# A recurrent branch woven into the attention stage of a decoder layer, in steps of eleven

**Trace summary.** The page is one execution under the profiler, slowest core; times in us unless marked ns, Lnnn a source line. Parts: engine busy times, 40 slices in busy tenths (PEclk is TensorE's granted clock), DMA queues, the critical chain, the costliest instruction groups (busy, mean ns, idle before and its releaser), DMA issues.

```text
span 4632.6 us, 55460 instructions; the slowest of 8 cores (4540.7 to 4632.6 us)
## 1 busy us (share of the span) xinstructions
PE 3132.2 (68%) x17104; PEld 1512.1 (33%) x17104; DVE 1928.5 (42%) x3606; ACT 1620.5 (35%) x2822; POOL 982.3 (21%) x997
## 2 busy tenths in 40 slices
PE   5600333333322699888998989864899898888973
PEld 5300111111101344444444434442444444443431
DVE  2200444444436334333343113484555555444548
ACT  4200444444442345444455321231333333332310
POOL 0100333333320000000000000033444444333433
PEclk8755666666666889999899579977999999999865
DMA  8699993443354999999999021325876888889348
GB/s 284 152 115 109 110 111 72 80 82 72 73 98 59 115 114 114 113 114 114 114 113 114 1 64 44 124 99 164 311 263 245 272 290 284 298 276 276 111 151 312
DMA packets 251564, 698.09 MB, mean 151 GB/s; under 512 B 109008, under 2 KB 113536, under 8 KB 233680
## 3 DMA queue, kind: packets, MB, share of 16 engines
q0 software_dynamic: 155456, 560.87, 61.2%
q1 hardware_dynamic: 93520, 125.29, 8.2%
q10 hardware_dynamic: 2304, 8.39, 0.4%
HBM read 1294.67 MB, written 295.70 MB: 343 GB/s over the span
## 4 chain that ended last, share of the span: by engine, by line
PE 51%; DMA 13%; DVE 11%; issue 7%; another core or an unknown queue 6%; POOL 5%; ACT 5%; SPq 0%; POOLq 0%; DVEq 0%; ACTq 0%
PE pb L1536 11%; PE pb L1561 6%; DMA arena<-wd_scr,arena 6%; PE pb L775 4%; PE pb L751 4%; PE pb L748 3%; PE pb L795 3%; DMA arena<-wu_scr,arena 3%; PE pbt L805 3%; PE pb L1051 2%; PE pbt L820 2%; DVE arena L514 2%; DMA arena<-x_all 2%; POOL arena L564 2%
## 5 line engine op out<-in xcount | busy, mean ns | idle before, releaser
L1536 PE MATMUL pb<-arena 128*128 128x512 bf16 x3072 | 727.8, 392 | 71.0 <-DMA arena<-wu_scr,arena 71.0
L1614 DVE TENSOR_TENSOR arena<-pb,arena 128x512 f32<-128x512 f32 x384 | 245.7, 680 | 632.2 <-PE pb L1536 580.6
L1536 PEld LDWEIGHTS pb<-arena 128*128 128x128 bf16 x3072 | 303.0, 100 | 440.9 <-issue 150.5
L863 ACT ACTIVATE arena<-pb 128x512 bf16<-128x512 f32 (+3 forms) x640 | 343.2, 560 | 270.5 <-PE pb L751 209.4
L1561 PE MATMUL pb<-arena 128*128 128x512 bf16 x1536 | 375.1, 401 | 59.4 <-DMA arena<-wd_scr,arena 52.9
L383 PE MATMUL pb<-arena 128*128 128x512 bf16 x384 | 147.7, 554 | 327.3 <-DVE arena L472 297.0
L1481 POOL DMA_INDIRECT arena<-wu_scr,arena x192 | 189.8, 989 | 417.4 <-PE pbt L1523 319.0
L394 PE MATMUL pb<-arena 128*128 128x512 bf16 x48 | 26.3, 548 | 365.8 <-POOL arena L549 365.8
L775 PE MATMUL pb<-arena 128*128 128x129 bf16 x2368 | 268.3, 240 | 0.0
L748 PE MATMUL pb<-arena 128*128 128x512 bf16 (+3 forms) x642 | 264.4, 412 | 5.6 <-DVE arena L983 5.6
L172 POOL DMA_DIRECT2D wu_scr<-w_up x64 | 46.6, 737 | 966.7 <-DMA wu_scr<-w_up 530.4
(11 more groups left out here) (307 smaller groups left out, 5641.0 us busy)
## 6 DMA issues: line engine op xcount, KB each, us to landing
wu_scr<-w_up POOLq DMA_DIRECT2D x64, 2048.0 KB, 76.7
wd_scr<-w_down POOLq DMA_DIRECT2D x32, 2048.0 KB, 77.3
yall_scr<-arena SPq DMA_DIRECT2D x96, 512.0 KB
arena<-ada_w POOLq DMA_DIRECT2D x12, 2048.0 KB, 15.2
arena<-x_all SPq DMA_DIRECT2D x48, 512.0 KB, 9.7
arena<-win_scr SPq DMA_DIRECT2D x40, 256.0 KB, 37.3
x_scr<-arena SPq DMA_DIRECT2D x16, 512.0 KB, 2.8
arena<-x_scr SPq DMA_DIRECT2D x16, 512.0 KB
```

The costliest lines, as they stand in the source:

```text
L863: e.activation(out=pT[n % 4][:, 0:nq], in_=S[n % 3][:, 0:nq], func=AF.Exp, scale=SCALE).then_inc(*A.tick("exp", n))
L1536: m = e.matmul(UP[h][s][:, :], lhsT=xeT[b][:, half * 4 + k, :], rhs=wup[half][b][:, k, s * D + h * 512:s * D + (h + 1) * 512], start=(half ...
L1614: e.tensor_tensor(out=dst, in0=UP[h][s][:, :], in1=bias[b][:, c0:c0 + 512], op=ALU.add).then_inc(*V.tick("gl"[s] + str(h), u))
```

**Starting point.**

- time of the kernel before, median of 3 runs: 4760.91 us (4633.59 to 4849.14)
- time of the profiled execution: 4634.24 us
- its span, slowest core: 4632.6 us (cores 4540.7 to 4632.6)
- granted clock of the cores: 0.801 to 0.822
- busy share: PE 68%, DVE 42%, ACT 35%, POOL 21%
- chain that ended last: PE 51%, DMA 13%, DVE 11%, issue 7%, POOL 5%, ACT 5%

**Computes.**

```python
def reference(x, c, positions, ...):
    mod = silu(c) @ ada_w + ada_b                         # sh1, sc1, g1, sh2, sc2, g2
    h = rms_norm(x, norm1_g) * (1 + sc1) + sh1
    xr, gr, q, k, v, gl = split(h @ w_in)                 # 7 blocks of 1024 columns
    y_rnn = recurrent_branch(xr, gr, ...)                 # conv of width 4, two gates, linear scan, gelu(gr)
    y_att = moba_attention(rope(rms_norm(q)), rope(rms_norm(k)), v)   # 8 heads of 128, own block + top 3 of 16
    z = einsum('bsgi,gid->bsgd', stack([y_rnn, y_att]), w_branch)
    x = x + g1 * (sum(sigmoid(gl + b_gate) * z) @ w_out)
    h2 = rms_norm(x, norm2_g) * (1 + sc2) + sh2
    return x + g2 * moe_ffn(h2, ...)                      # top 4 of 32 experts
```

**Modification.** The recurrent and the table stages are gone. In attention, `recurrent(n)` runs in every step on PE, ACT, DVE and GpSimd; piece r starts its first part at step 11 r - 76, and its parts follow at fixed distances. All its matmuls use one PSUM bank, taken from the scores, which keep two. There are two buffer sets, and channels are done one after the other. Results of both branches go to memory in pieces of 512 tokens, and the merge loads both. The rotary angles are worked out in the norm stage on 128 partitions, before the first scaling of x. Casts: up to eight in flight, one every nine steps of attention (71 there, with the casts of the mixer's weights among them), 25 in the merge.

```diff
-        cast_out = [count("cast_out%d" % i, 16) for i in range(4)]
+        cast_out = [count("cast_out%d" % i, 16) for i in range(8)]
+        MIX0 = 55
+        ATT_CASTS = 71
...
 (norm)
-            NX = 5
+            NX = 4
+                rotary_angles(e)
                 for i in range(32):
                     if i % 2 == 0:
                         e.wait_ge(*A.at("rstd", i // 2))
...
-        phases.append(phase_rnn())
-        phases.append(phase_tables())
...
 (attention)
-            S = [pb[0], pb[1], pb[2]]
+            S = [pb[0], pb[1]]
+            R = pb[2][:, :]
+            RS = 11
+            def rnn_at(n, k):
+                r, rest = divmod(n - k + 76, RS)
+                return r if rest == 0 and 0 <= r < 64 else None
+            def rnn_own(n, k):
+                r = rnn_at(n, k)
+                return r if r is not None and r % 2 == 1 else None
...
 (attention, PE)
                 for n in steps:
-                    if 0 <= n + 2 < N:
-                        scores(n + 2)
+                    if 0 <= n + 1 < N:
+                        scores(n + 1)
+                    recurrent(n)
...
-                    if n >= 3:
-                        e.wait_ge(*A.at("exp", n - 3))
+                    if n >= 2:
+                        e.wait_ge(*A.at("exp", n - 2))
...
+                def recurrent(n):                        # PE
+                    r = rnn_at(n, 0)
+                    if r is not None:
+                        if r:
+                            e.wait_ge(*RA.at("g" if r % 2 == 0 else "eg", r - 1))
+                        for k in range(8):
+                            m = e.matmul(R, lhsT=wx[c % 2][:, k, :], rhs=hT[:, k, j * 512:(j + 1) * 512], start=(k == 0), stop=(k == 7))
+                    r = rnn_at(n, 4)
+                    if r is not None:
+                        e.wait_ge(*RV.at("xb", r))
+                        e.wait_ge(*RG.at("xcb", r))
+                        e.matmul(R, lhsT=wga[:, r // 8, :], rhs=B[r % 2]["xcb"], start=True, stop=True).then_inc(*RP.tick("r", r))
+                    r = rnn_at(n, 6)
+                    if r is not None:
+                        e.wait_ge(*RA.at("er", r))
+                        e.matmul(R, lhsT=wgx[:, r // 8, :], rhs=B[r % 2]["xcb"], start=True, stop=True).then_inc(*RP.tick("i", r))
+                    r = rnn_own(n, 8)
+                    if r is not None:
+                        e.wait_ge(*RA.at("eg", r))
+                        for k in range(8):
+                            m = e.matmul(R, lhsT=wg[c % 2][:, k, :], rhs=hT[:, k, j * 512:(j + 1) * 512], start=(k == 0), stop=(k == 7))
...
 (attention, ACT: recurrent(n) behind exp, the projections' items and the output)
+                    step 5: er = Exp(R); 6: Ln, Exp; 7: eg = Exp(R), a2 = Exp; 8: aa = Exp, Ln; 9: Exp, odd r: Copy of R
+                    step 10: Ln, Exp; odd r: 13: Square; 16: Exp; 17: Ln, Exp
 (attention, DVE)
+                    step 1: copy R, two taps; 2: two taps; 11: first column; 13: scan, carry; odd r: 15, 18: products
 (attention, GpSimd)
-                for j in range(40, 3 * NE):
-                    cast_weights(e, j)
+                for n in steps:
+                    if n >= -40 and (n + 40) % 9 == 0:
+                        m = (n + 40) // 9
+                        if m < MIX0:
+                            cast_weights(e, m)
...
+                    step 3: xcb; 8: 1 - a2; 11: two products; odd r: 14: one operation
...
 (merge)
-                for c in range(8):
-                    e.dma_start(out=yR[:, c, :], in_=yr_d[c]).then_inc(*yr_in.tick("all"))
                 for m in range(8):
+                    if m == 1:
+                        for pc in range(4):
+                            sl = slice(pc * 512, (pc + 1) * 512)
+                            e.dma_start(out=yR[:, :, sl], in_=yr_d[:, :, sl].rearrange("c p t -> p c t")).then_inc(*yr_in[pc].tick("all"))
+                            e.dma_start(out=yT[:, :, sl], in_=ya_d[:, :, sl].rearrange("c p t -> p c t")).then_inc(*yr_in[pc].tick("all"))
...
             def pool(e):
-                pass
+                for j in range(ATT_CASTS, 3 * NE):
+                    cast_weights(e, j)
```

More of the change, by code:

```diff
@@ L190, in phase_norm @@
             ss = AR.get(F32, [32]); lnv = AR.get(F32, [32]); rstd = AR.get(F32, [32])
+            fq = AR.get(F32, [2]); pos_in = loaded("pos")
+            save = AR.off
+            AR.off = off_mix
+            posi = AR.get(I32, [1024]); ang = AR.get(F32, [1024]); tq = AR.get(F32, [1024]); ki = AR.get(I32, [1024]); kf = AR.get(F32, [1024])
+            rr = [AR.get(F32, [1024]) for _ in range(2)]
+            AR.off = save
             AR.pop()
-            xnb = [mixT[:, i // 2, (i % 2) * D:(i % 2 + 1) * D] if i < 16 else yT[:, (i - 16) // 2, (i % 2) * D:(i % 2 + 1) * D] for i in range(32)]
+            TWO_PI = 6.283185307179586
+            C1 = 6.28125
+            C2 = TWO_PI - C1
+            xnb = [mixT[:, i // 2, (i % 2) * D:(i % 2 + 1) * D] if i < 16 else xnb_hi[:, (i - 16) // 2, (i % 2) * D:(i % 2 + 1) * D] for i in range(32)]
             lo = [pbt[0][:, :], pb[0][:, :].bitcast(BF16)]
@@ L197, in sp @@
                 e.dma_start(out=ccol, in_=c_col).then_inc(*c_in.tick("c"))
+                e.dma_start(out=fq, in_=freq_d).then_inc(*pos_in.tick("all"))
+                for q in range(4):
+                    e.dma_start(out=posi[q * 32:(q + 1) * 32, :], in_=pos[:, q * 1024:(q + 1) * 1024].partition_broadcast(32)).then_inc(*pos_in.tick("all"))
                 for dst, src in ((abcol, ada_b_col), (n1g, n1g_col)):
@@ L276, in pe, with rotary_angles, done @@
                         m.then_inc(*P.tick("mod", g))
+            def rotary_angles(e):
+                def done(ins, *name):
+                    ins.then_inc(*V.tick(*name))
+                    e.wait_ge(*V.at(*name))
+                e.wait_ge(*pos_in.at("all"))
+                done(e.tensor_copy(out=ang, in_=posi), "ang0")
+                done(e.tensor_scalar(out=ang, in0=ang, scalar1=fq[:, 0:1], scalar2=None, op0=ALU.mult), "ang")
+                for w, off in ((0, 0.0), (1, np.pi / 2)):
+                    done(e.tensor_scalar(out=tq, in0=ang, scalar1=float(off), scalar2=1.0 / TWO_PI, op0=ALU.add, op1=ALU.mult), "tq", w)
+                    done(e.tensor_copy(out=ki, in_=tq), "ki", w)
+                    done(e.tensor_copy(out=kf, in_=ki), "kf", w)
+                    done(e.scalar_tensor_tensor(out=rr[w], in0=kf, scalar=-C1, in1=ang, op0=ALU.mult, op1=ALU.add), "rr1", w)
+                    done(e.scalar_tensor_tensor(out=rr[w], in0=kf, scalar=-C2, in1=rr[w], op0=ALU.mult, op1=ALU.add), "rr2", w)
+                    done(e.tensor_scalar(out=rr[w], in0=rr[w], scalar1=float(off), scalar2=3.14159, op0=ALU.add, op1=ALU.min), "rr3", w)
+                    done(e.tensor_scalar(out=rr[w], in0=rr[w], scalar1=-3.14159, scalar2=None, op0=ALU.max), "rr", w)
             def dve(e):
@@ L656, in phase_att @@
+            yr_out = [count("yr_out%d" % i, 16) for i in range(2)]
             SCALE = 128.0 ** -0.5
+            AR.off = off_h
             AR.push()
+            C32 = AR.get(BF16, [LT], parts=32); S32 = AR.get(BF16, [LT], parts=32)
+            qgc = AR.get(F32, [1]); kgc = AR.get(F32, [1]); rmf = AR.get(F32, [32])
+            cw = AR.get(F32, [8, 4]); cb = AR.get(F32, [8]); nba = AR.get(F32, [8]); nbx = AR.get(F32, [8])
+            s1 = AR.get(F32, [8]); s2 = AR.get(F32, [8]); lam = s2
@@ new lines, in phase_att @@
+            wga = AR.get(BF16, [8, 128]); wgx = AR.get(BF16, [8, 128])
+            wx = [AR.get(BF16, [8, 128]) for _ in range(2)]; wg = [AR.get(BF16, [8, 128]) for _ in range(2)]
+            ys = [AR.get(BF16, [512]) for _ in range(2)]; xb = AR.get(F32, [515]); hist = AR.get(F32, [3]); carry = AR.get(F32, [1]); fx = AR.get(F32, [1])
+            B = [dict(xc=AR.get(F32, [512]), xcb=AR.get(BF16, [512]), er=AR.get(F32, [512]), eg=AR.get(F32, [512]),
+                      aa=AR.get(F32, [512]), a2=AR.get(F32, [512])) for _ in range(2)]
@@ L670, in phase_att @@
             pT = [AR.get(BF16, [512]) for _ in range(4)]
[L671 removed]
+            yat = [AR.get(BF16, [512]) for _ in range(2)]; zero = AR.get(BF16, [258]); yb = AR.get(BF16, [4, 128]); rl = AR.get(F32, [4])
             assert AR.off <= off_mix
@@ new lines, in phase_att, with channel_weights @@
+            win3 = w_in.rearrange("(k p) n -> p k n", p=128)
+            def pool(e):
+                def channel_weights(c):
+                    if c >= 2:
+                        e.wait_ge(*RP.at("x", (c - 2) * 8 + 7))
+                        e.wait_ge(*RP.at("g", (c - 2) * 8 + 7))
+                    e.dma_start(out=wx[c % 2], in_=win3[:, :, c * 128:(c + 1) * 128]).then_inc(*wx_in[c % 2].tick(c))
+                    e.dma_start(out=wg[c % 2], in_=win3[:, :, D + c * 128:D + (c + 1) * 128]).then_inc(*wg_in[c % 2].tick(c))
```

(206 more changed lines are left out.)

405 lines of the change are left out of this document (79 added, 326 removed).

**Predicted.** PE was taken to bound attention with the woven work, at about 2.3 us a step. The terms summed as 4634 - 1200 + 350 + 70 + 15 = 3869 us; predicted 3870 us, between 3690 and 4080 us.

**Outcome.** Run time went down by 6.8%.

| | before | after |
|---|---|---|
| median of 4 runs each | 4697.25 us (4623.54 to 4849.14) | 4318.27 us (4300.57 to 4326.04) |
| profiled execution, its span | 4634.24, 4632.6 us | 4326.04, 4324.5 us |
| last matmul of attention starts at | 2702.1 us | 1882.3 us |
| last matmul of the merge starts at | 2945.8 us | 2620.2 us |
| from there to the end of the span | 1686.8 us | 1704.3 us |

The ratio is 0.9324 (95% interval 0.9269 to 0.938): 6.8% faster, where 16.5% was forecast.

The account below looks back on a forecast made before the run.

Parts of the forecast that it names:

- Removing the recurrent and the table stage takes 1200 us off the path: Ahead of the experts: both stages, from about 240 to 1440 us and all on the path, go, saving 1200 us.
- weaving adds 350: In attention: with the recurrent work woven in, at about 2.3 us a step, 720 steps cost 350 us more than before.
- the rotary angles in the norm stage 15: Ahead of the first scaling of x: working out the angles there adds about 15 us.
- The step was forecast at 2.3 us: In attention: 1.81 us before, 0.32 us of added matmuls and 0.15 to 0.2 us of stalls, about 2.3 us.
- PE bounds attention: In attention: PE is the limit, at 265 of 300 us busy before; ACT rises to 1.54 us a step, under PE.
- the casts are only a load that keeps up at one in nine steps: In attention: casts take 19 us each; one every nine steps is one in 20 us, which the queue keeps up with.
- The merge loses about 70 us: In the merge: 17 x 19 = 325 us of casts and slowed weight slices cost about 70 us more than 300 us.
- Behind the merge nothing changes: In the experts: their time should not change.
- the single PSUM bank locks the steps at 3.5 us or more: In attention, rival: single bank and in-order engines lock steps to the recurrent chain; stage 2500 us, kernel about 4750; slower 0.01.

**Why the forecast had the direction and missed the size.**

**Main cause.** Taking the two stages away and weaving their work into attention brought attention's end forward by 820 us. The kernel gained only 308 us of that (4634 to 4326 us in the profiled executions), because the casts of the weights, about 20 us each and 105 in all, then reached past the end of attention, to 2452 us, and the merge could not load its inputs beside them: 244 us from the last matmul of attention to that of the merge became 738 us. With plain stores of 6.3 us each in place of the merge's 25 casts the kernel took 4053.6 us. With these casts moved behind the route stage the merge fell from 686 to 238 us and the kernel still took 4365.0 us. With ten of them moved up into attention it took 4286.4 us. With all recurrent work left out of attention it still took 4281.1 us.

- *Removing the recurrent and the table stage takes 1200 us off the path, weaving adds 350, the rotary angles in the norm stage 15: attention ends 835 us sooner.* It ended 820 us sooner, so the sum was right; its terms were less so, and their errors cancel. The two stages had taken 1244 us (205 to 1449 us), attention grew by 417 us (1253 to 1670 us up to its last matmul), and the stages ahead of it took 7 us more. The step was forecast at 2.3 us and was 2.41 us while projections of a next head go with it.
- *PE bounds attention, and the casts are only a load that keeps up at one in nine steps.* Right for PE up to 1700 us: 1103 of the 1300 us from 400 us on busy. But the last head has no projections beside it, 93 steps pass in 185 us (1.99 us each), and 11 casts were issued between 1715 and 1871 us, one in 16 us. GpSimd's drain at the stage's end then took 66 us and held the barrier until 1938 us, 53 us after the last work. This wait was not in the sum.
- *The merge loses about 70 us to the 25 casts issued in it and to its weight slices, of which four are loaded for each eighth of it.* This is the step that failed: it lost about 446 us (686 us for about 240), and with the drain 494. I had counted 17 casts of 19 us, 325 us, as if the merge ran beside them and the last eight could land behind it, and had put the slices at 62.5 us landing as if one set in flight hid it. In fact all 25 casts stood before it: they took 514 us, 20.6 us each, and the merge did a quarter of its matmuls before they were done. A transfer of 1024 lines took 30 to 31 us beside them, so the four slices of an eighth of the merge took 120 us against 28 us of matmuls, and eight result loads went ahead of them, 250 us, which I had not priced at all. The base was wrong as well: I gave the merge of before 300 us and it took about 240, so that my own 370 us would have been 130 more and not 70.
- *Behind the merge nothing changes.* 1687 us became 1704 us. Right.
- *The kernel gets slower only if the single PSUM bank locks the steps at 3.5 us or more.* At 2.41 us a step nothing came near it.

With the plain stores the 4054 us were still 184 above the forecast: attention ended 21 us later than the sum had it, the part behind the merge took 27 us more than before, and 136 us lay in between, where the barrier came 57 us after the last work and the merge then waited 145 us for its loads while the stores ran.

What I missed as a whole: before the change the casts had about 2270 us (213 to 2484 us) to be issued in, and the DMA engines did nothing from 2560 to 2700 us; when the stages above them shrink by 820 us, 104 casts at 19 to 20 us are 1980 to 2080 us. From 212 us on that ends near 2240 us (an estimate from their spacing), behind the 2122 us that attention's end and a merge of 240 us would give. The real line lies later: without the recurrent work the DMA engines were at 0.96 or more from 200 to 2380 us, and only then was the merge free of the casts. The kernel itself reached 2452 us. Part of that is the pace of one cast in nine steps, 21.7 us, which left the DMA engines at 0.72 from 1100 to 1700 us; one in eight had the casts issued 100 us sooner, but the drain took 66 us more. The sum should have had the casts as a second line, to be compared with the engines' line; in the kernel without recurrent work they set the end of the attention stage already.

"DMA: Bandwidth & Descriptors" of the Trainium skill says in the section "SWDGE vs HWDGE vs iDMA" that a DMA which casts can be issued from GpSimd alone. The trace has all casts on GpSimd's queue; whether a cast through the engines and a plain store would be lighter was not tried: the plain stores above wrote data that lay on the chip, without the loads of f32 weights that a real cast needs.

**What to carry to other kernels.**

When stages are folded into one another, add up the background transfers that ran beneath them, in their own series (count times the spacing when several are in flight), and compare that end with the new end of the engines' work: the later one counts. Where background casts overlap a stage that must load its operands, price each load by what such a load took beside them, not by its time alone (here 31 us against 8 to 16), and look for the drain at a barrier that comes behind them. An experiment that makes the suspected transfer cheaper says more than one that moves it: moving casts gained 40 us at most, putting light stores in place of 25 gained 272 us.

**What the hardware showed unexpectedly.**

- A transfer of 1024 lines took about 31 us beside casts with 1 KB lines and 30 us with 256-byte lines. Without casts, in the kernel that had them behind the route stage, the 1 KB ones landed in 8 to 16 us, several in flight.
- The same 8 MB in a quarter of the lines (4 KB each) took half the time beside casts, 123 us for 250.
- GpSimd's drain at the end of attention took longer the more densely casts had been issued: 66 to 76 us in the four kernels with one in nine steps, 132 us with one in eight, 139 us with no recurrent work, where each waited for an earlier one. After it eight new casts were issued without a wait, so the older ones had landed. That fits a drain that waits for the queue's transfers; no run isolates it.
- PE's granted clock was 0.56 in the 514 us of the merge in which PE was busy for 69 us, and 0.98 in the 173 us after it, busy for 168.
- The page counts 33 casts of w_down for 32 needed: step 644 of attention and the merge both issue cast 71.
